# A two-layer hybrid decoder step on one core: the short sequences' state products, 32 rows for each half instead of 64

## The diff under test

Each product reads 32 of the 64 rows of `xend` and `bmask`: the first half rows 0 to 31 (sequences 0 to 3), the second rows 32 to 63 (sequences 4 to 7). The rows left out are those on which `bmask` is zero in the columns of that half. Columns, banks, order and signals are as before.

```diff
@@ -1075,8 +1075,9 @@
                         mm.then_inc(s2_done, 1)
                     pe.wait_ge(xend_ready, CH * g + 1)
                     for q in range(2):
-                        pe.matmul(bank[7 - 3 * q][:, :], xend[0:NS, j * P:(j + 1) * P],
-                                  bmask[0:NS, 4 * q:4 * q + 4, :], start=True, stop=True).then_inc(st_mm, 1)
+                        rows_ = slice(q * NS // 2, (q + 1) * NS // 2)
+                        pe.matmul(bank[7 - 3 * q][:, :], xend[rows_, j * P:(j + 1) * P],
+                                  bmask[rows_, 4 * q:4 * q + 4, :], start=True, stop=True).then_inc(st_mm, 1)
```

## What the kernel has to compute

```python
def ssd_scan(x, dt, A, Bm, Cm, h0, chunk):
    ...
    decay_to_end = jnp.exp(acs[:, :, -1:] - acs)
    chunk_states = jnp.einsum('bclgn,bclgr,bclgrp->bcgrpn', Bm, decay_to_end * dt, x)
    chunk_decay = jnp.exp(acs[:, :, -1])

    def step(h, inp):
        s_c, d_c = inp
        return d_c[..., None, None] * h + s_c, h
    h_last, h_prev = lax.scan(step, h0, ...)
    ...
```

## Baseline

| | us |
|---|---|
| three runs | 3306.63, 3306.17, 3304.14 |
| median | 3306.17 |
| span of the profiled execution | 3302.3 |
| TensorE busy, matmul | 3216.6 (97%) |
| TensorE busy, weight load (runs beside the matmuls) | 3049.1 (92%) |
| VectorE busy | 1517.2 (46%) |
| GpSimd busy | 1006.9 (30%) |
| ScalarE busy | 896.4 (27%) |

### Its profile

The page is one execution under the profiler, slowest core; times in us unless marked ns, Lnnn a source line. Parts: engine busy times, 40 slices in busy tenths (PEclk is TensorE's granted clock), DMA queues, the critical chain, the costliest instruction groups (busy, mean ns, idle before and its releaser), DMA issues.

```text
span 3302.3 us, 48825 instructions
## 1 busy us (share of the span) xinstructions
PE 3216.6 (97%) x19000; PEld 3049.1 (92%) x19000; DVE 1517.2 (46%) x2665; ACT 896.4 (27%) x1533; POOL 1006.9 (30%) x866
## 2 busy tenths in 40 slices
PE   7999999999999998999999999999979999999998
PEld 6994999999999997898998989989869999999997
DVE  3007263233322349566575756757574232223334
ACT  4226241111111123443333424333322111111112
POOL 5114252223222224323233232322343222223220
PEclk9999999999999999999999999999989999999999
DMA  4110111111111111121211111121101111111111
GB/s 122 39 38 18 33 46 45 43 40 44 44 44 44 39 44 32 33 67 32 61 34 46 54 38 55 34 59 35 46 28 45 45 38 44 44 44 44 44 40 59
DMA packets 224647, 147.64 MB, mean 45 GB/s; under 512 B 6659, under 2 KB 206435, under 8 KB 224481
## 3 DMA queue, kind: packets, MB, share of 16 engines
q1 hardware_dynamic: 224344, 145.90, 15.1%
q10 hardware_dynamic: 176, 0.02, 0.0%
HBM read 131.18 MB, written 15.44 MB: 44 GB/s over the span
## 4 chain that ended last, share of the span: by engine, by line
PE 86%; DVE 6%; issue 4%; POOL 2%; ACT 1%; DMA 0%; POOLq 0%; DVEq 0%; SPq 0%; ACTq 0%
PE bank L623 74%; PE bank L614 3%; PE bank L1035 2%; PE bank L1040 1%; DVE arena L1676 1%; PE bank L1041 1%; POOL arena L2280 1%; PE bank L1010 1%; PE bank L772 1%; POOL wlo L2110 1%; PE bank L782 1%; PE bank L783 1%; DVE arena L1703 1%; PE bank L1152 0%; PE bank L1006 0%
## 5 line engine op out<-in xcount | busy, mean ns | idle before, releaser
L623 PE MATMUL bank<-xhi,whi 128*128 128x368 f32 x3840 | 1283.0, 334 | 17.9 <-POOL xlo L2131 5.5
L623 PE MATMUL bank<-xlo,whi 128*128 128x368 f32 x3840 | 1271.6, 331 | 0.0
L623 PE MATMUL bank<-xhi,wlo 128*128 128x368 f32 x3840 | 1268.4, 330 | 0.0
L2110 POOL TENSOR_TENSOR wlo<-stage,whi 128x1024 fp32r<-128x1024 f32 x192 | 466.0, 2427 | 1435.6 <-ACT whi L1190 1435.5
L623 PEld LDWEIGHTS bank<-xhi,whi 128*128 128x128 f32 x3840 | 724.5, 189 | 31.5 <-issue 18.2
L623 PEld LDWEIGHTS bank<-xlo,whi 128*128 128x128 f32 x3840 | 723.3, 188 | 3.4 <-issue 0.3
L623 PEld LDWEIGHTS bank<-xhi,wlo 128*128 128x128 f32 x3840 | 723.7, 188 | 0.0
L623 PE MATMUL bank<-ahi,whi 128*128 128x368 f32 x1440 | 492.8, 342 | 10.3 <-DVE h L1965 6.1
L623 PE MATMUL bank<-alo,whi 128*128 128x368 f32 x1440 | 477.4, 332 | 0.0
L623 PE MATMUL bank<-ahi,wlo 128*128 128x368 f32 x1440 | 477.3, 331 | 0.0
L1190 ACT ACTIVATE whi<-stage 128x1024 fp32r<-128x1024 f32 x220 | 231.0, 1050 | 640.2 <-PE bank L623 637.0
(11 more groups left out here) (223 smaller groups left out, 2985.0 us busy)
## 6 DMA issues: line engine op xcount, KB each, us to landing
stage<-in_ssd_w_in SPq DMA_DIRECT2D x48, 512.0 KB, 4.0
stage<-in_ffn_w_gate SPq DMA_DIRECT2D x44, 512.0 KB, 3.8
stage<-in_ffn_w_up SPq DMA_DIRECT2D x44, 512.0 KB, 3.8
stage<-in_ffn_w_down SPq DMA_DIRECT2D x44, 512.0 KB, 3.7
stage<-in_cf_w_pw SPq DMA_DIRECT2D x24, 512.0 KB, 4.1
arena<-in_state_ssm SPq DMA_DIRECT2D x16, 512.0 KB, 4.7
out_ss_s<-arena SPq DMA_DIRECT2D x16, 512.0 KB, 3.3
stage<-in_ssd_w_out SPq DMA_DIRECT2D x16, 512.0 KB, 5.2
```

Source lines behind the costliest of these rows:

```text
L623: mm = pe.matmul(bank[b][:, 0:TC], w[:, slot, w0:w0 + P], x[:, k, cs], start=n == 0, stop=n == 3 * len(offs) - 1)
L2110: pool.tensor_tensor(wlo[:, slot, :], stage[:, slot, :], whi[:, slot, :].bitcast(F32), ALU.subtract)\
```

## Expected

TensorE was taken to set the pace where the change acts. Seven useful pairs at 0.45 us (3.1 us) plus some 0.2 us in the first group: 3306.2 - 3.3 = 3302.9; predicted 3303.0 us, between 3299.2 and 3306.8.

## Timing with the edit

The edit cost 0.62% of the run time.

The changed kernel took 3327.6 us (median of four, 3324.1 to 3329.8) against 3306.4 us: 21.2 us more, a ratio of 1.0062 with a 95% interval from 1.0050 to 1.0074. It is slower by about 0.6%.

The account below looks back on a forecast made before the run.

Parts of the forecast that it names:

- Instructions don't get shorter: Changed products on TensorE: each still streams 512 columns in two records, so a 589 ns record should not get shorter.
- A quarter of each pair overlaps, 0.45 us: Changed pairs: only the first half's second record overlaps the second half's first, saving about 0.45 of 1.91 us.
- The first pair's gain is kept: First pair of each group, dense products following directly: its gain reaches the end, 7 x 0.45 = 3.1 us.
- In the second pair an earlier product only lengthens the wait: Second pair, where TensorE already waits 0.23 us for VectorE: finishing earlier only lengthens that wait, with no gain.
- the emptying of the array: Between the halves: no overlap, and switching rows costs some 0.2 us a pair, giving 3307.6 to 3309.4 us; slower 0.06.

## Looking back

### Why the prediction was wrong

In each of the 8 groups the changed products come as two pairs, one for each half of the group's channels; dense products follow the first pair, and behind the second TensorE comes to a wait for VectorE. The prediction was 3303.0 us; 3327.6 was measured.

The main cause: the 0.85 us that the second pair of each group gave became a longer TensorE wait, 1.1 instead of 0.23 us, and at the end of this wait TensorE's clock fell from 2.4 to 1.2 GHz for about 10 us in six of the seven groups after the first. Such a fall makes the group 4.6 us longer (146.7 instead of 142.1 us). Six falls cost 27.6 us, the first pairs gain 7 x 0.85 = 6.0 us, net 21.6 us; the medians differ by 21.2 us, and in the two profiles the part from the first changed product to the end by 20.6.

- **Instructions don't get shorter.** Right: the median record went from 589 to 640 ns.
- **A quarter of each pair overlaps, 0.45 us.** Mis-sized by half: both records of one half ran beside both of the other, and a pair went from 1.91 to 1.06 us, 0.85 us less. The prediction took the queue's order to keep the second half behind the first record of the first; the weight loads and the products of both halves start together (within 0.01 us). The Trainium skill, page "TensorE: Matmul & The Clock Gate", section "Part 3: Packing small matmuls — row/col tiling", says that weight loads for other rows are pulled ahead of running products, and that products on distinct rows run beside each other; the trace agrees, with 1.06 us for two halves that took 1.91 us one behind the other.
- **The first pair's gain is kept.** Right for the groups themselves: with only the first pair changed, the time from the first changed product to the last group's wait was 6.2 us less (993.8 instead of 1000.0 us) and none of the seven groups had a fall. The whole run's 3304.5 us isn't clearly less than the 3306.7 of the kernel before.
- **In the second pair an earlier product only lengthens the wait.** This is the step that failed. The wait grew as said, from 0.23 to 1.1 us, but the prediction put the longer wait at nothing, and the clock's falls after it cost 4.6 us each. It is work taken away in front of a point that TensorE can't pass earlier, since GpSimd and VectorE set it (VectorE's addition waits 5.89 us for GpSimd before and after). With the whole change in place and 1.2 us of dense products put into the wait, the clock fell in none of the seven groups and the kernel took 3300.3 us. With the overlap in the first pair only, it fell in none either. Of two kernels with that same first pair, the one whose second pair is as before (a wait of 0.24 us) had no fall, and the one whose second pair has half its columns (a wait of 1.1 us) had five full falls and a short one. So the loss is neither in the overlap itself nor in the emptying of the array that the prediction named as its strongest way to slower.
- **Are the fewer rows to blame?** Not for the six falls. With 64 rows in the second pair, half its columns and so the same wait, behind a first pair that overlaps, the kernel took 3328.5 us, with full falls in the last five groups and a short one in the second. But the rows may count for something: with both halves on the same 32 rows, so without overlap and with no wait longer than before, the clock fell twice, for 6.8 and 3.4 us, and the kernel took 3314.1 us. That is one profile, in which the time from the first changed product to the last group's wait grew by 4.1 us.
- **Why six and not one.** The same wait behind a first pair as before was followed by one fall with 64 rows in the second pair (3313.6 us) and by two with the change on the second pair alone (3313.5 us). What goes with the many falls is the group's length: a fall that makes it 146.7 us is followed by one in the next group, every time in two kernels, and the ones that made it 147.6 or 146.1 us weren't. So whether a wait brings a fall most likely hangs on when it comes. That isn't shown by itself: both kernels with many falls also have the changed first pair, and no run changed the group's length in another way. What in the clock's control sets that time stays open.

The Trainium skill, same page, section "Part 1: The HAM clock gate (the "warmup" mystery)", says that a hardware monitor halves TensorE's clock by how busy the engine has been of late. The traces agree: the two levels are 1.00 and 0.50, and with the whole change it falls in six of seven groups with the wait of 1.1 us and in none with the wait filled.

Left open: in the profiles the unchanged parts differ too. The part ahead of the first changed product took 1356.9 us after and 1353.0 before. Most of this is the clock as well: it was at half for 30.7 us there, against 23.9, and 6.8 us more at half cost 3.4. Why wasn't followed. Such differences of some microseconds are why the run with the first pair alone can't be told from no change.

### What to carry to other kernels

Before a product on TensorE is shortened, look at what ends the next wait behind it: where another engine does, the time saved becomes idle time there, and that can cost far more than nothing when it brings the clock down for the dense work that follows. Read the granted clock around every such wait in the trace after, and fill the wait with dense work that is ready (here the third tile of the output projection: 3327.6 us became 3300.3). In a loop, compare the time from one pass to the next, since a fall that happens once can happen in every pass.

### What the hardware showed that was not expected

- Two products of 32 rows on different rows of the array, into different banks, ran side by side, although each is two records issued in a row: 1.06 us for the pair, 1.91 with both on the same 32 rows.
- A wait of 1.1 us in a stream that is otherwise 97% busy could bring about 10 us at half clock, though not every such wait did (one fall in seven with 64 rows everywhere), and falls repeated from group to group at a spacing of 146.7 us, but not at 147.6 or 146.1.
- In one profile the clock fell twice, for 6.8 and 3.4 us, with a wait of no more than 0.24 us, where the pair used 32 rows instead of 64 and took the same 1.91 us.
